# Where the operands of the split matmuls begin: x's chunks 1,280 bytes apart, x and the gated tile 192 bytes past a multiple of 256, the rounded weights at a multiple

**Profiler page.** The page is one execution under the profiler, slowest core; times in us unless marked ns, Lnnn a source line. Parts: engine busy times, 40 slices in busy tenths (PEclk is TensorE's granted clock), DMA queues, the critical chain, the costliest instruction groups (busy, mean ns, idle before and its releaser), DMA issues.

```text
span 3002.4 us, 61920 instructions
## 1 busy us (share of the span) xinstructions
PE 2868.9 (96%) x21863; PEld 2726.0 (91%) x21863; DVE 2021.2 (67%) x4423; ACT 1544.1 (51%) x3335; POOL 594.4 (20%) x649
## 2 busy tenths in 40 slices
PE   9898989999999999989889999999998999998999
PEld 8688879999999987888889999999987899986999
DVE  5758887777677655769877666666675856555565
ACT  7453344555555544642445555555544655554554
POOL 4522670001010013114650000000043410012100
PEclk9999999999999999999999999999997999997999
DMA  4035416677667543245227555555543045540454
GB/s 148 28 115 166 132 35 215 208 234 233 208 226 228 183 142 118 64 137 186 89 76 224 185 186 185 184 186 185 186 141 121 15 145 185 161 149 31 146 187 134
DMA packets 140813, 458.24 MB, mean 153 GB/s; under 512 B 15792, under 2 KB 33584, under 8 KB 140656
## 3 DMA queue, kind: packets, MB, share of 16 engines
q1 hardware_dynamic: 135120, 436.75, 45.9%
q0 software_dynamic: 5536, 19.47, 2.2%
HBM read 446.65 MB, written 9.50 MB: 152 GB/s over the span
## 4 chain that ended last, share of the span: by engine, by line
PE 87%; DVE 5%; ACT 4%; POOL 2%; issue 1%; DMA 0%; DVEq 0%; POOLq 0%; ACTq 0%; SPq 0%
PE banks L795 64%; PE banks L970 7%; PE banks L993 3%; PE banks L1092 2%; POOL x_lo L2465 2%; PE banks L826 2%; PE banks L890 2%; PE banks L821 1%; ACT w_hi L506 1%; PE banks L1225 1%; PE banks L1194 1%; ACT arena L1449 1%; DVE onehot L2057 0%; PE banks L1188 0%; ACT arena L1429 0%
## 5 line engine op out<-in xcount | busy, mean ns | idle before, releaser
L513 DVE TENSOR_TENSOR w_lo<-ring,w_hi 128x512 fp32r<-128x512 f32 x1464 | 1023.2, 706 | 705.5 <-ACT w_hi L506 698.8
L506 ACT ACTIVATE w_hi<-ring 128x512 fp32r<-128x512 f32 x1464 | 916.1, 631 | 887.8 <-PE banks L795 840.8
L795 PE MATMUL banks<-gated_all,w_hi 128*128 128x256 f32 x5120 | 921.4, 281 | 10.3 <-DVE gated_all L2116 10.0
L795 PE MATMUL banks<-x_hi,w_hi 128*128 128x256 f32 (+1 forms) x3072 | 879.8, 286 | 25.5 <-POOL x_lo L2465 9.3
L795 PE MATMUL banks<-x_lo,w_hi 128*128 128x256 f32 (+1 forms) x3072 | 868.7, 283 | 0.0
L795 PE MATMUL banks<-x_hi,w_lo 128*128 128x256 f32 (+1 forms) x3072 | 868.7, 283 | 0.0
L795 PEld LDWEIGHTS banks<-gated_all,w_hi 128*128 128x128 f32 x5120 | 783.5, 188 | 13.2 <-issue 9.1
L795 PE MATMUL banks<-gated_all,w_lo 128*128 128x256 f32 x2560 | 715.3, 279 | 0.0
L795 PEld LDWEIGHTS banks<-x_hi,w_hi 128*128 128x128 f32 x3072 | 581.9, 189 | 45.6 <-POOL x_lo L2465 18.0
L795 PEld LDWEIGHTS banks<-x_hi,w_lo 128*128 128x128 f32 x3072 | 582.8, 190 | 0.0
L795 PEld LDWEIGHTS banks<-x_lo,w_hi 128*128 128x128 f32 x3072 | 579.6, 189 | 0.6
(11 more groups left out here) (333 smaller groups left out, 2860.0 us busy)
## 6 DMA issues: line engine op xcount, KB each, us to landing
ring<-in_peer_v SPq DMA_DIRECT2D x256, 512.0 KB, 3.5
ring<-in_peer_u SPq DMA_DIRECT2D x192, 512.0 KB, 3.6
arena<-in_peer_u SPq DMA_DIRECT2D x64, 512.0 KB, 3.7
ring<-in_mlp_up SPq DMA_DIRECT2D x64, 512.0 KB, 3.6
ring<-in_mlp_down SPq DMA_DIRECT2D x64, 512.0 KB, 3.6
ring<-w_peer_query SPq DMA_DIRECT2D x32, 512.0 KB, 3.6
ring<-w_fox_proj SPq DMA_DIRECT2D x24, 512.0 KB, 3.6
ring<-w_nsa_proj SPq DMA_DIRECT2D x20, 512.0 KB, 3.6
```

The source lines that it names most:

```text
L506: act.activation(w_hi[:, hn % SPLITS], raw_half(hn), ACT.Copy).then_inc(hi_ready, 1)
L513: dve.tensor_tensor(w_lo[:, hn % SPLITS], raw_half(hn), w_hi[:, hn % SPLITS].bitcast(F32), ALU.subtract)\
L795: mm = pe.matmul(out, w_at(w), x, start=start and j == 0, stop=stop and j == 2, skip_group_check=True)
```

**Timings so far.**

| what | value |
|---|---|
| time, median of 3 (lowest to highest) | 2992.06 us (2991.8 to 2997.78) |
| profiled execution, its span | 3004.24 us, 3002.4 us |
| TensorE matmul busy | 2868.9 us, 96% |
| weight load, VectorE, ScalarE, GpSimd busy | 91%, 67%, 51%, 20% |
| share of TensorE in the chain that ended last | 87%, of which the split products (L795) 64% |
| granted TensorE clock, mean | 0.975 of full speed |
| hidden wait of the split products for weights (L513) | 8.0 us in all |

**Reference program.**

```python
def peer(h, wq, sk1, sk2, u_tab, v_tab):
    ...
        act = jax.nn.gelu(jnp.einsum('cd,chkd->chk', xc, u), approximate=False)
        return jnp.einsum('chk,chkd->cd', gate * act, v)
```

**Modification.**

`x_hi` and `x_lo` get rows of 320 elements, of which 272 are used, so that all chunks begin at the same place modulo 256 bytes. `placed` adds a filler tensor so that a tile begins at a wanted place modulo 256: the tokens of x that follow the 16 meta tokens at 192, the gated tile at 192, `w_hi` and `w_lo` at 0. To make room, `onehot1` shares the second row of `meta_row`. The shapes and offsets of the `keep_warm` matmuls change too; the number of them no longer shrinks for wide ones.

```diff
+ROW = 256
+MOVED_AT = 192
+X_STEP = 320
...
+        def placed(name, shape, at, dt=F32):
+            fill = (at - nc.sbuf_base) % ROW
+            if fill:
+                sb(f"{name}_before", [P, fill // 4])
+            assert nc.sbuf_base % ROW == at
+            return sb(name, shape, dt)
         h = sb("h", [P, NC, T0])
-        x_hi = sb("x_hi", [P, NC, T0], F32R)
-        x_lo = sb("x_lo", [P, NC, T0], F32R)
+        x_hi = placed("x_hi", [P, NC, X_STEP], (MOVED_AT - 4 * META) % ROW, F32R)[:, :, 0:T0]
+        x_lo = placed("x_lo", [P, NC, X_STEP], (MOVED_AT - 4 * META) % ROW, F32R)[:, :, 0:T0]
...
-        w_hi = sb("w_hi", [P, SPLITS, HALF], F32R)
-        w_lo = sb("w_lo", [P, SPLITS, HALF], F32R)
-        gated_all = sb("gated_all", [P, 16 + 4 * SEQ], F32R)
-        gated_both = gated_all[:, 16:].rearrange("p (j b t) -> p j b t", j=2, b=2)
+        gated_all = placed("gated_all", [P, 4 * SEQ], MOVED_AT, F32R)
+        gated_both = gated_all[:, :].rearrange("p (j b t) -> p j b t", j=2, b=2)
+        w_hi = placed("w_hi", [P, SPLITS, HALF], 0, F32R)
+        w_lo = placed("w_lo", [P, SPLITS, HALF], 0, F32R)
...
-        onehot1 = sb("onehot1", [P, 4, 2, KEYS])
         meta_row = sb("meta_row", [P, 2, D])
+        onehot1 = meta_row[:, 1].rearrange("p (a t k) -> p a t k", a=4, t=2)
...
-            warm_shapes = iter([(SEQ, 0)] + [(SEQ, at) for at in (0, 4, 16, 2, 1, 8, 32, 24, 48, 64, 96, 40, 80, 112, 128, 160, 192, 224, 256)]
-                               + [(512, 0), (512, 64), (512, 16), (240, 0), (240, 64), (224, 0), (224, 64), (192, 0), (128, 0),
-                                  (512, 128), (240, 16), (240, 128), (SEQ, 512), (SEQ, 640), (512, 512)] + [(SEQ, 0)] * 9)
+            by_scale = iter([4, 44, 52, 56, 60, 36, 12, 20, 28, 112, 48, 80, 240, 304, 0])
+            by_width = iter([(240, 48), (512, 48), (240, 32), (224, 48), (512, 32), (192, 48), (512, 16), (512, 0)])
             def keep_warm(n):
-                cols, at = next(warm_shapes)
-                for _ in range(n * SEQ // cols):
+                cols, at = SEQ, 48
+                if n in (WARM_SCALE, WARM_DIFF):
+                    at = next(by_scale, 48)
+                elif n == WARM_SQUARES:
+                    cols, at = next(by_width, (SEQ, 48))
+                for _ in range(n):
                     pe.matmul(banks[:, 7, 0:cols], gated_all[:, 0:P], gated_all[:, at:at + cols], start=True, stop=True)
```

**Estimate beforehand.** TensorE was taken to bound the kernel; 9 us lost on gated steps, 7 us on x's steps and 1 or 2 us on fillers, reaching the end nearly whole, gave 3,004 us, 8 times in 10 between 2,955 and 3,026.

**After the run.** Change in run time: -1.6%.

The changed kernel took 2948.26 us (median of 4) beside 2993.03 us before, a ratio of 0.9837 with a 95% interval of 0.9803 to 0.9872: 1.6% faster. One execution, at 2985.4 us, is not part of the ratio, though it is one of the four behind the median. The profiled execution has a span of 2951.8 us, 50.6 us less than the 3002.4 us before.

What follows compares the result with a forecast made beforehand.

Steps and rivals of the forecast that it cites:

- What bounds the kernel: Whole kernel: TensorE, 96% of the span busy and 87% of the chain of waits, 64% in the split products' line.
- the condition that the distance between weights and moving rows is what counts: Split products: if position against the weights counts, +192 is the worst of four; less effect if only absolute address matters.
- The trace already holds that case: x's chunks 1 and 5: Split products: these chunks already lay at +192, so their 0.3574 us was taken for every step after the change.
- the reading from single chunks: First kernel's dense layers: mean step by position, 0.355 us at +128, 0.3574 at +192, 0.356 at 0, 0.3524 at +64.
- The loss of 16 us: Split products: gated steps lose 3.4 ns each, 9 us in all; x's steps lose 2.2 ns each, 7 us.
- 1 or 2 for the fillers: Filler matmuls: some are now wider and may add 1 or 2 us.
- The rival that was named: All 16,896 products: 2.3 ns less each, from filler bursts, saving 39 us, ending at 2,953; faster by over 0.2%: 0.36.
- Its condition that the weights lie on a multiple of 256: Rival's premise: the filler bursts' 2.3 ns a matmul, with weights on a multiple of 256, holds for all products.

**Why the prediction was wrong.**

The main cause of the gain: with every moving row 192 bytes past the weights, modulo 256 (a distance of +192), TensorE can run the split products at 113.4 ns a matmul, or 0.340 us for a step, the three matmuls of one product. The kernel before reached that pace nowhere in its dense loops, the long runs of split products in the four dense layers (118 ns). In the profiled execution the first dense loop fell by it from 518.76 to 498.05 us for the same 4,392 matmuls. It is the distance that does it: with x, the gated tile and the weights all moved 64 bytes further the kernel took 2947.3 us, the whole gain, while with the weights alone at their new place it took 3003.95 us and with the moving rows alone at theirs 3010.1 us, both slower than before. Why the distance matters, no run shows.

Point by point:

- What bounds the kernel was right: TensorE's split products. Its busy time fell by 49.7 us and the span by 50.6; 33.5 us of that lie in the four dense loops.
- The forecast stood on the condition that the distance between weights and moving rows is what counts, and that held. The absolute address does not matter, as far as one shift of everything by 64 bytes and one of the weights by 256 show.
- The step that failed: "The trace already holds that case: x's chunks 1 and 5". In the kernel before, these two of x's eight chunks lay at +192, and their steps of 0.3574 us made +192 the worst of four distances and the price of every step after the change. The reading itself was right, 0.357 us in the whole trace. But those were single steps of three matmuls at +192, between one at +128 and one at 0. Where all rows lie at +192, the step takes 0.340 us or, in the longer of two paces, 0.353, and not 0.357. With x alone put to its old places the gated tile's 24 matmuls in a row, still at +192, kept only 0.353 in the dense loops, and the time was 2994.89 us, no gain. With the gated tile alone put back, x's runs of 24 had 0.340 in one dense loop of four, and 10 us were gained. So the pace of a step is not a sum of prices by position; it depends on what runs around it.
- At +128 the reading from single chunks did hold: they show 0.356 us in the trace of the kernel before (the prediction read 0.355 from fewer steps), and a kernel with everything at +128 ran at 0.356 throughout. At +64 the gated tile's runs of eight steps kept 0.354 when that tile alone was put back; a kernel with everything at +64 was not run.
- The loss of 16 us, with 1 or 2 for the fillers (matmuls whose result nobody reads), therefore came out as a gain of 45 us, and the time fell below the range.
- The rival that was named gave 2,953 us and was the better forecast, in part by luck. It took 2.3 ns off every matmul, because one burst of 14 fillers at +192 was 0.03 us shorter than another; measured were 4.7 ns a matmul in the first dense loop and 0.3 in the second. Its condition that the weights lie on a multiple of 256 is not needed: the gain is there with the weights 64 past one. And a filler burst loads the same weights again and again, while the products take them in turn.

The Trainium skill's page "SBUF — State Buffer", section "A bandwidth-pool intuition that's wrong (but worth ruling out)", lists a second, independent read port for TensorE's weight loads beside that of the moving operand. If nothing else joined the two reads, the distance between them would change nothing. The runs disagree: the same matmuls took 0.356 us a step at +128 and 0.340 or 0.353 at +192, at a granted clock of 1.00; the measurement decides. Whether the two reads meet in the memory, or something between it and the array waits, no run shows.

Two more things stay open. What puts a loop into one pace or the other was not tried: the changed kernel had 0.340 in three of its four dense loops, the one moved 64 bytes on in two, the one with the weights 256 bytes further in all. And only +128 and +192 were run for all operands at once, so +192 is not shown to be the best.

**What to carry to other kernels.**

Where TensorE streams without a pause, the distance in SBUF between the weights and the moving rows is a size to try out: here 64 bytes, from +128 to +192 for all operands, were worth 2% of the whole kernel (3010.1 beside 2948.26 us), for some padding and no instruction. Read such a pace from start to start, over long stretches in which all operands have the placement in question; a few steps in a mixed surrounding can have even the sign wrong. And put the operands that alternate in one loop all to the same distance, since here correcting only x or only the second tile gave 10 us or nothing out of 45.

**What the runs showed of the hardware.**

There are two exact paces for the same work at the same distance. The second dense loop took 533.11 us for 4,524 matmuls in the changed kernel and with everything moved 64 bytes on (117.84 ns each), and 513.02 us with the weights 256 bytes further (113.40 ns); all three have +192 throughout. It took 533.11 us also with the gated tile at +64 and x at +192. In these traces a loop with all operands at +192 that begins at one pace keeps it while TensorE never pauses, over 4,392 matmuls and half a millisecond, and changes are seen behind pauses. This would explain why single executions of one program scatter: 2937.01 to 2974.18 us with everything moved 64 bytes on and 2934.68 to 2965.26 with the weights 256 bytes further. The kernel with all rows at +128, which shows one pace only, stayed between 3009.94 and 3010.42 us. Two of the scattered executions have traces: the one of 2974.18 us ran its first two loops at the long pace, the one of 2934.68 us at the short, and these two loops differ by 19.5 and 20.1 us, which makes up the 39.5 us between them. With the long pace in the third and fourth loops too (4.4 ns for each of some 1,500 matmuls in either) the time would be some 2,987 us, as an estimate from these numbers. The changed kernel's longest execution, 2985.4 us, would fit that, but has no trace. So most of the gain depends on the pace that an execution happens to get.

For the interval between matmuls of 256 columns at the full clock, the Trainium skill's page "TensorE: Matmul & The Clock Gate", section "Back-to-back issue gap", has a formula (columns / 2.4 + 2.5 ns) that gives 109.2 ns, as an estimate from that page, for matmuls by themselves. The shortest steady pace of these runs, with a weight load before each matmul, was 113.4 ns, and the longest of a dense loop with one distance 118.7 (521.45 us for 4,392 matmuls with everything at +128).
